# Hybrid decoder trunk, two layers: order of the 512- and 256-column matmuls inside an output tile of the stationary-weight products

### What is the reference?

```python
for layer in range(2):
    mix = retention_pool_mixer(x, ...) if layer == 0 else swa_sink_attention(x, ...)
    x = layer_norm(alpha * x + mix, ...)
    x = layer_norm(alpha * x + conv_glu_ffn(x, ...), ...)

def conv_glu_ffn(x, w_in, conv_w, conv_b, w_out):      # w_in 2048 x 11264, w_out 5632 x 2048
    h = x @ w_in
    hc = conv_b + causal_conv3(h, conv_w)
    gate, val = split(hc, 2)
    return (gelu(gate) * val) @ w_out
```

### What does the change do?

`turned_tile` no longer alternates. For one output tile of a step, the four 512-column matmuls (blocks 0 to 3, `w_hi`) run first, then the four 256-column ones (`w_lo`) into the same bank. The number of matmuls, their shapes, operands and weight loads stay, as do the waits and the releases. `turned_step` stays as it was: 224 of the 3360 pairs run there, and the other 3136, in 784 tiles, run in `turned_tile`.

```diff
             def turned_tile(s, kg, bank, j):
 
+                c = slice(P * j, P * j + P)
                 for k in range(GK):
-                    ins = turned_mm(s, kg, k, bank, j)
+                    mm(ps[:, bank], w_hi[:, s % HI, k, c], T[:, GK * kg + k], start=kg == 0 and k == 0, stop=False)
+                for k in range(GK):
+                    ins = mm(ps[:, bank, 0:SEQ], w_lo[:, s % LO, k, c], T[:, GK * kg + k, 0:SEQ], start=False,
+                             stop=kg == KG - 1 and k == GK - 1)
                 return ins
```

### What did one profiled run look like?

One profiled execution on the slowest core, in us unless ns is written; L12 is line 12 of the kernel. 1 busy time (PEld: TensorE's weight loads), 2 busy tenths in 40 slices (PEclk: granted clock), 3 DMA queues, 4 the chain that ended last, 5 costly groups with the idle time before them and its releaser, 6 DMA issues.

```text
span 2162.8 us, 27677 instructions
## 1 busy us (share of the span) xinstructions
PE 2097.6 (97%) x10996; PEld 1788.2 (83%) x10996; DVE 1455.7 (67%) x1564; ACT 902.5 (42%) x852; POOL 90.6 (4%) x29
## 2 busy tenths in 40 slices
PE   8999998999999999999989999989999999999996
PEld 7888887788888888888877888778888888888885
DVE  5434455967766667767777666586776767767677
ACT  4443435434433434434443554444343334434341
POOL 0000000200000000000003000030000000000001
PEclk9999999999999999999999999999999999999998
DMA  8664373565555555555544335446555555555551
GB/s 303 221 194 156 114 260 133 196 206 183 192 178 192 193 191 178 193 191 180 176 160 161 118 117 179 153 156 233 179 189 194 180 190 193 175 195 193 192 178 58
DMA packets 194077, 390.39 MB, mean 180 GB/s; under 512 B 6409, under 2 KB 8803, under 8 KB 192995
## 3 DMA queue, kind: packets, MB, share of 16 engines
q1 hardware_dynamic: 193731, 389.31, 53.7%
q10 hardware_dynamic: 288, 0.26, 0.1%
HBM read 387.18 MB, written 2.10 MB: 180 GB/s over the span
## 4 chain that ended last, share of the span: by engine, by line
PE 95%; DVE 3%; ACT 1%; issue 0%; DMA 0%; DVEq 0%; ACTq 0%
PE ps L1099 36%; PE ps L1100 18%; PE ps L1116 12%; PE ps L1118 12%; PE ps L1117 12%; DVE w_lo L698 1%; DVE T L758 1%; PE ps L1128 1%; PE ps L1382 1%; PE ps L1365 0%; PE ps L1247 0%; DVE xres L798 0%; ACT w_hi L455 0%; PE ps L1358 0%; PE ps L1356 0%
## 5 line engine op out<-in xcount | busy, mean ns | idle before, releaser
L1099 PE MATMUL ps<-T,w_hi 128*128 128x512 f32 x3360 | 1205.9, 403 | 26.0 <-DVE T L758 13.9
L698 DVE TENSOR_TENSOR w_lo<-raw,w_hi 128x2048 fp32r<-128x2048 f32 x355 | 839.9, 2368 | 460.8 <-PE ps L1100 350.2
L455 ACT ACTIVATE w_hi<-raw 128x2048 fp32r<-128x2048 f32 x355 | 680.7, 1919 | 1041.9 <-PE ps L1100 626.2
L1100 PE MATMUL ps<-T,w_lo 128*128 128x256 f32 x3360 | 951.3, 283 | 0.0
L1099 PEld LDWEIGHTS ps<-T,w_hi 128*128 128x128 f32 x3360 | 640.0, 190 | 188.2 <-DVE T L758 17.0
L1100 PEld LDWEIGHTS ps<-T,w_lo 128*128 128x128 f32 x3360 | 644.2, 192 | 0.7
L1116 PE MATMUL ps<-w_hi,gT 128*128 128x512 f32 x672 | 262.3, 390 | 0.0
L1118 PE MATMUL ps<-w_hi,gT 128*128 128x512 f32 x672 | 262.0, 390 | 0.0
L1117 PE MATMUL ps<-w_lo,gT 128*128 128x512 f32 x672 | 261.8, 390 | 0.0
L1116 PE MATMUL ps<-w_hi,T 128*128 128x512 f32 (+1 forms) x512 | 199.0, 389 | 0.7 <-DVE T L712 0.7
L1118 PE MATMUL ps<-w_hi,T 128*128 128x512 f32 (+1 forms) x512 | 197.0, 385 | 0.0
(11 more groups left out here) (126 smaller groups left out, 811.9 us busy)
## 6 DMA issues: line engine op xcount, KB each, us to landing
raw<-ffn_w_in SPq DMA_DIRECT2D x176, 1024.0 KB, 5.0
raw<-ffn_w_out SPq DMA_DIRECT2D x88, 1024.0 KB, 5.0
raw<-even_w_in SPq DMA_DIRECT2D x39, 1024.0 KB, 5.2
raw<-attn_w_qkv SPq DMA_DIRECT2D x20, 1024.0 KB, 5.2
raw<-even_w_out SPq DMA_DIRECT2D x16, 1024.0 KB, 5.1
raw<-attn_w_out SPq DMA_DIRECT2D x16, 1024.0 KB, 5.0
arena<-ln_gain SPq DMA_DIRECT2D x4, 1024.0 KB, 7.2
arena<-ln_bias SPq DMA_DIRECT2D x4, 1024.0 KB, 9.2
```

Of the source, the lines that this page charges most:

```text
L455: nc.scalar.activation(w_hi[:, s % HI], raw[:, s % RAW], ACT.Copy).then_inc(hi_ready, 1)
L698: vec.tensor_tensor(w_lo[:, s % LO], raw[:, s % RAW], w_hi[:, s % HI].bitcast(F32), ALU.subtract).then_inc(lo_ready, 1)
L1099: mm(ps[:, bank], w_hi[:, s % HI, k, c], T[:, t], start=kg == 0 and k == 0, stop=False)
L1100: return mm(ps[:, bank, 0:SEQ], w_lo[:, s % LO, k, c], T[:, t, 0:SEQ], start=False, stop=kg == KG - 1 and k == GK - 1)
```

### How long did it take before?

| what | value |
|---|---|
| timed executions | 2163.34, 2164.05, 2165.15 us |
| profiled execution, span of its instructions | 2162.8 us |
| PE busy | 97% of the span |
| PE weight loads (overlap PE) | 83% |
| VectorE / ScalarE / GpSimd busy | 67% / 42% / 4% |
| chain that ended last, PE's share | 95% |
| of it the two lines of `turned_mm` | 36% (512 columns) + 18% (256 columns) |
| mean granted TensorE clock | 0.985 of full speed |
| HBM traffic | 180 GB/s over the span |

### Did it help?

Change in run time: -0.24%.

The changed kernel takes 2160.01 us (median of 12 runs, 2157.32 to 2160.79) against 2164.61 us for the kernel before (12 runs), a ratio of 0.9976 with a 95% interval of 0.9969 to 0.9984. It is faster by 4.6 us. The forecast was 2141 us with a range of 2132 to 2164 us: the direction came out and the time lies in the range, whose upper end stood for no gain at all, but only a fifth of the 23 us came.

What follows compares the result with a forecast made beforehand. TensorE, busy 97%, was taken to bound the kernel. Saving 8.5 ns on 3136 pairs gives 27 us, or 20 us if each tile's first 512-column matmul keeps its surcharge; about 23 us off makes 2141 us, range 2132 to 2164.

Steps and rivals of the forecast that it cites:

- the 23 us: Forecast saving over the 3136 pairs in `turned_tile`, between 27 us (uniform pace) and 20 us (three quarters of that).
- That TensorE's pace sets the time, and that order moves it: TensorE, 97% busy, bounds the kernel, so matmul start-to-start time goes straight to the end time, if order matters at all.
- That the surcharge belongs to the order and not to the operands: In alternation the extra cost comes from neighbouring sizes; if from operands, time stays at 2164 us (within 0.2%: chance 0.2).
- the surcharge: Extra cost of an alternating pair, 0.3534 us, over both sizes in uniform runs, 0.345 us: 8 to 9 ns.
- That four in a row already have the uniform price, all or all but the first: Grouped 512-column matmuls in `turned_tile` take 0.2266 us; 27 us saved, or 20 us if each tile's first keeps its surcharge.
- That all 3136 pairs start from 0.3534 us: Every alternating pair in `turned_tile` takes 0.3534 us, read from 32 pairs in 11.31 us, and can save 8.5 ns.
- That no other engine holds the gain back: No engine besides TensorE would limit the saving, VectorE being busy 67%.
- That the run of `w_lo` loads does not hold the kernel up: Loads under 0.12 us of streaming each stay hidden; otherwise 10 ns for three matmuls per tile gives 2188 us (slower: chance 0.05).

### Why was the prediction wrong in size?

The main cause of the small gain: a run of four 512-column matmuls behind 256-column ones is too short to reach the pace of a long run. In the changed kernel they take 0.2325 us each, not the 0.2266 us that was carried over from runs of dozens of plain matmuls (activations stationary, weights moving). With the tiles grouped so that sixteen 512-column matmuls stand in a row, the same matmuls took 0.228 us each and the kernel 2151.24 us; with eight in a row 0.230 us and 2152.77 us; with four in a row, as in the change, 0.2325 us and 2160.01 us. A pair of one matmul of each size so saves 2.6 ns where the 23 us stood for 7.4 ns: over 3136 pairs that is 15 us of the 18 us that are missing. The other 3 us or so are missing because some 400 pairs were quick in alternation already.

- **That TensorE's pace sets the time, and that order moves it: right.** The same matmuls, loads and operands in four orders took 2164, 2160, 2153 and 2151 us, with PE 97% busy before and after the change.
- **That the surcharge belongs to the order and not to the operands: right.** When the second matmul was widened to 512 columns, so that the stream had one size, the same weights and tokens ran at 0.2268 us a matmul. In the changed kernel itself, the first four `w_hi` matmuls behind a long run of plain ones take 0.2275 us each.
- **That four in a row already have the uniform price, all or all but the first: this step failed.** The price was read from 47 plain matmuls late in a long run. The beginning of such a run was not looked at: behind a change of size the first nine plain matmuls of another run took 0.231 us each, and only the next ones 0.2269. With sixteen in a row the first five still take 0.228 to 0.236 us and the rest 0.227 us. The one surcharge that the forecast left, for the first 512-column matmul of a tile, was too small: all four pay. A tile of four pairs takes 1.403 us, where the forecast had 1.380 us at best and the alternation 1.414 us.
- **That all 3136 pairs start from 0.3534 us: this failed too.** That pace was read in one chunk (64 pairs) of the first FFN, and 2560 pairs have it. Of the other 576 (the two input projections and two chunks of the first FFN), some 400 alternated at 0.3467 us, the sum of what both sizes take in long runs, and there the change costs: 0.3508 against 0.3467 us. The last 176, in bursts of 16 in attention, changed by 0.2 us in all. The sum with measured numbers is 2560 pairs times 2.6 ns, 6.7 us gained, less 400 times 4.1 ns, 1.6 us lost, less 0.2 us. That is 4.9 us, against 4.6 us measured. So close a match is in part luck: in the two profiled executions, one chunk in attention and one in the second FFN were 1.1 and 1.4 us shorter after the change, because their stretch at the lower clock level (1.2 GHz) ended sooner (mean granted clock 0.94 and 0.93 in these chunks, 0.88 before), and a wait of 1.1 us came in.
- **That no other engine holds the gain back: right in the main.** PE waited 44.8 us in all before and 46.5 us after. The wait of 1.1 us that came in is for a VectorE instruction of the first FFN that took 4.13 us in this execution and 0.69 us in that of the kernel before; with eight 512-column matmuls in a row it was there, with sixteen it was not.
- **That the run of `w_lo` loads does not hold the kernel up: right.** The four 256-column matmuls of a tile took 0.118 us each, as forecast. With the `w_lo` matmuls widened to 384 columns, and so a longer cover over the loads, the 512-column matmuls still took 0.230 us, and the kernel 2328.04 us, where 2327 us was worked out for a surcharge by size and 2315 us for one by short cover.

What is shown is that the surcharge comes with a change of size and dies out along a run. What it is inside TensorE is not shown, and a cover too short for the weight loads (their records are 0.188 us long) is made unlikely, not ruled out. Nor is it settled why the alternation holds one of two paces for a whole chunk. With two small matmuls put ahead of each FFN chunk of the kernel before, one chunk went from 0.3466 to 0.3531 us a pair and another from 0.3534 to 0.3466, those of the FFN loops stayed as they were, and a chunk in attention with nothing put ahead of it went from 0.3467 to 0.3533.

The Trainium skill, page "TensorE: Matmul & The Clock Gate", section "Wait — 56ns, not 53.3ns?", puts back-to-back matmuls of 512 columns at 215.7 ns from start to start at the higher clock level. This case's traces differ: here every matmul loads weights of its own, and no settled run of 512 columns went below 0.2266 us a matmul, at a granted clock of 1.00 (2.4 GHz).

### What carries over to other kernels?

A pace read from the middle of a long uniform run does not hold for short runs: read the starts one by one behind each change, and see how many matmuls pass until they are even. Where two sizes must share a stream, group more of one size (here eight or sixteen instead of four, for about 8 us more; the two were not told apart). Leave each wait where it stood: when sixteen were grouped with a wait for PSUM banks moved to the head of the chunk, PE waited 23.6 us there and the kernel took 2178.47 us, and with the wait put back 2151.24 us. Before a pattern is called dear, look whether it runs at the same price everywhere.

### What did the runs show of the hardware that was not expected?

- After a change between 512 and 256 columns, or between 512 and 384, the first five to nine 512-column matmuls take about 0.231 us each, the following ones 0.2267 us; one run of each size together loses about 22 ns with runs of eight as with sixteen.
- Strict alternation of 512 and 256 columns has two steady paces, 0.3467 and 0.3534 us a pair, and each was held for 64 pairs and more. The same chunk ran at either in different kernels.
- Two 64-row float32 matmuls of 128 columns at the head of a chunk, between 512-column ones, cost 0.62 us a place, nearly three times a settled 512-column slot.
